# First stage of a hybrid decoder layer: raw operands loaded into the low-part tiles, square sums taken from token-major rows of x

## The chip, the cores and the metric

The kernel runs on the 8 cores of one Trainium2 chip. Each core has a matrix engine (TensorE, called PE in the profile), three engines for element-wise work (VectorE or DVE, ScalarE or ACT, GpSimd or POOL) and an engine that mostly issues transfers (SyncE or SP). The engines run their own instruction streams and meet through semaphores. Every core takes 128 of the 1024 tokens as its own and computes their output rows; there is no exchange between cores. The metric is the device time of the slowest core in microseconds (us).

## The reference

One layer works on x (1024 tokens by 1024 features):

```
xn   = x * rsqrt(mean(x*x, features) + 1e-6) * pre_norm
proj = xn @ w_in            # split into the columns of two head groups
GLA:  q, k, v, low-rank gate input, SiLU gate   -> gated linear attention, RMS norm, times gate
NSA:  q, (k, v) for compressed / selected / window branches, branch gates, SiLU gate
      -> three softmax attentions mixed by sigmoid gates, times gate
h    = x + rms_norm(concat(GLA, NSA) @ w_out)
out  = h + rms_norm((p @ ple_proj) * sigmoid(h @ ple_gate))
```

The change touches only the beginning: the inverse rms of each token, and those projections that are made for all 1024 tokens (selected keys and values with the low-rank gate input, 272 columns, called slc; the inputs of the compressed branch, 256 columns, called cmp; GLA keys and window keys and values, 512 columns, called gla_win).

## The kernel before

Operands are float32. Each one is split into a rounded part ("hi") and the rest ("lo"), and each product is three matmuls (hi by hi, hi by lo, lo by hi). x comes transposed (in_xT): 8 blocks k of 128 features by 1024 tokens. ScalarE makes the hi parts (x also times the pre-norm gain), VectorE the lo part of x, GpSimd the lo parts of the weights.

The order on every engine is written out by hand. For each k SP loads one x block and one w_keys block (1040 columns: slc, gla_win, cmp side by side) into a ring of three stages (`x_raw`, `w_raw`), and waits with load k for the readers of load k - 3. TensorE accumulates over k the cmp projection (banks 0 to 3, 12 matmuls of 512 columns) and tokens 0 to 255 of slc ("slots" 0 and 1, 6 matmuls of 272 columns). Beside this ScalarE squares each raw x block (L1088) and VectorE adds the squares up (L1472) and copies the core's own tokens times the gain (L1481).

Then TensorE sums the squares over partitions with 8 one-column matmuls (L691), VectorE makes means (L1499), GpSimd the power -1/2 (L1379). Nothing can be read out of the slc banks before this, as each read scales by the inverse rms. TensorE goes on with slots 2 and 3 (`slc_unit`, 24 matmuls of 272 columns each), then spreads the inverse rms into rows over all partitions (L700, from two diagonals that VectorE made in L1508), and does slots 4 to 7. ScalarE copies the rows (L1106). VectorE reads each slot (`slc`, L1513 and L1521), and multiplies the cmp banks by the rows (`cmp_in`, L1533, 16 instructions in two groups of 8 with slots 4 and 5 between them). The next projection `gw_unit(0)` needs VectorE's read of slot 6, since it uses the same bank. After that follow the gla_win slots mixed with the projections of the core's own tokens (w_own), whose first two loads SP issues when the stage ring is free.

Of the kernel before, what the change touches and what calls it, by code (L numbers as in the profile page):

```python
# [1959 lines left out]
```

## Time and profile before

| | us |
|---|---|
| median of 3 runs (lowest, highest) | 280.68 (279.85, 281.0) |
| profiled execution: time | 280.43 |
| profiled execution: span of its slowest core (4) | 278.6 |
| spans of the 8 cores | 272.4 to 278.6 |

The span runs from a core's first to its last instruction, so 1.83 us of the profiled execution lie around it. The busy shares of the slowest core are PE 91%, DVE 67%, ACT 54% and POOL 41% over the whole span. A share over the span says little of the stage that is changed, which ends at about 70 us; this stage is read from the timeline and from the stretches below. "Idle before" in square brackets at a row's end is the time that the engine stood still before the instruction, and behind the arrow is what ended it.

### The profile page before, as it was taken

The page shows a single profiled execution, that of the slowest core. Times are in us where ns is not written, and L with a number is a line of the kernel's source. Part 1 is how long each engine was busy: PE and PEld are TensorE (multiplying, and loading weights), DVE is VectorE, ACT ScalarE, POOL GpSimd, SP SyncE. Part 2 cuts the span into 40 slices and gives each one's busy share as a digit, 9 for nine tenths or more (in the row PEclk, how much of TensorE's full clock was granted, in tenths as well). Part 3 has the DMA queues.
Part 4 walks back from the last instruction along what each step waited for, and adds up shares of the span by engine and source line. Part 5 has one row for each costly group of instructions (what it writes and reads, how often), then busy time and mean ns, then how long its engine had stood idle before and what let it go on. Part 6 is the DMA issues. An engine that isn't in the chain of part 4 may idle for free.

```text
span 278.6 us, 3704 instructions; the slowest of 8 cores (272.4 to 278.6 us)
## 1 busy us (share of the span) xinstructions
PE 253.8 (91%) x1399; PEld 209.0 (75%) x1399; DVE 186.5 (67%) x307; ACT 151.7 (54%) x249; POOL 114.5 (41%) x88
## 2 busy tenths in 40 slices
PE   6889788999999997999997999897999989998990
PEld 4667578998988886878996957886888876653690
DVE  1389996678723998348598684487599666457533
ACT  3779750233665974273882357339556573774331
POOL 0499997100704323071233024972410982393000
PEclk9799997799999999999999999999799979999997
DMA  6989941700034340424809932001930299900001
GB/s 120 294 231 306 297 109 44 227 1 0 2 106 161 112 157 0 159 111 151 295 12 276 342 135 75 1 2 46 268 138 2 66 306 286 376 24 0 2 0 75
DMA packets 10662, 37.04 MB, mean 133 GB/s; under 512 B 1378, under 2 KB 2196, under 8 KB 10516
## 3 DMA queue, kind: packets, MB, share of 16 engines
q1 hardware_dynamic: 10644, 36.80, 41.8%
q8 instruction: 11, 0.18, 0.3%
q14 instruction: 7, 0.06, 0.1%
HBM read 36.27 MB, written 0.52 MB: 132 GB/s over the span
## 4 chain that ended last, share of the span: by engine, by line
PE 46%; DVE 15%; ACT 10%; POOL 10%; DMA 9%; issue 7%; SPq 1%; DVEq 0%; POOLq 0%; ACTq 0%
DMA w_raw<-in_w_keys 5%; DMA w_own<-in_w_own 4%; PE psum L963 4%; PE psum L994 3%; POOL w_slc_lo L1369 3%; PE psum L622 3%; POOL w_cmp_lo L1368 3%; PE psum L624 3%; PE psum L623 3%; PE psum L915 3%; PE psum L861 3%; PE psum L793 2%; PE psum L981 2%; PE psum L982 2%; PE psum L949 2%
## 5 line engine op out<-in xcount | busy, mean ns | idle before, releaser
L1395 POOL TENSOR_TENSOR w_own_lo<-w_own,w_own_hi 128x792 fp32r<-128x792 f32 x8 | 21.7, 2715 | 54.2 <-ACT w_own_hi L1159 54.2
L1812 DVE TENSOR_TENSOR pT_lo<-psum,pT_hi 128x512 fp32r<-128x512 f32 (+1 forms) x28 | 19.3, 688 | 16.1 <-ACT pT_hi L1288 16.1
L1288 ACT ACTIVATE pT_hi<-psum 128x512 fp32r<-128x512 f32 (+1 forms) x28 | 16.6, 594 | 13.7 <-PE psum L963 13.7
L622 PE MATMUL psum<-w_gla_win_hi,xT_hi 128*128 128x512 f32 (+1 forms) x64 | 22.7, 354 | 0.7 <-DVE gate_rank L1521 0.7
L624 PE MATMUL psum<-w_gla_win_hi,xT_lo 128*128 128x512 f32 (+1 forms) x64 | 22.4, 350 | 0.0
L623 PE MATMUL psum<-w_gla_win_lo,xT_hi 128*128 128x512 f32 (+1 forms) x64 | 22.4, 349 | 0.0
L1159 ACT ACTIVATE w_own_hi<-w_own 128x1816 fp32r<-128x1816 f32 x8 | 13.7, 1723 | 14.6 <-DMA w_own<-in_w_own 14.6
L1630 DVE TENSOR_TENSOR w_own_lo<-w_own,w_own_hi 128x1024 fp32r<-128x1024 f32 x8 | 10.8, 1351 | 11.4 <-ACT w_own_hi L1159 11.4
L810 PE MATMUL psum<-gla_k_dec_hi,x_tok_hi 128*128 128x256 f32 x56 | 16.2, 290 | 2.0 <-DVE x_tok_lo L1625 2.0
L1092 ACT ACTIVATE slc_keys<-psum,stats 128x256 f32<-128x256 f32 x8 | 3.8, 474 | 23.7 <-PE psum L624 13.5
L1425 POOL TENSOR_TENSOR p_slc<-p_slc,gate_over_sum 128x512 f32<-128x512 f32 x16 | 16.1, 1038 | 0.2
L1368 POOL TENSOR_TENSOR w_cmp_lo<-w_raw,w_cmp_hi 128x256 fp32r<-128x256 f32 x8 | 11.5, 1434 | 11.2 <-ACT w_slc_hi L1079 11.0
L812 PE MATMUL psum<-gla_k_dec_hi,x_tok_lo 128*128 128x256 f32 x56 | 15.8, 282 | 0.0
L811 PE MATMUL psum<-gla_k_dec_lo,x_tok_hi 128*128 128x256 f32 x56 | 15.8, 281 | 0.0
L1487 DVE SCALAR_TENSOR_TENSOR xT_lo<-x_raw,pre_gain,xT_hi 128x1024 fp32r<-128x1024 f32 x7 | 14.8, 2111 | 1.3 <-ACT xT_hi L1076 1.3
L622 PE MATMUL psum<-w_slc_hi,xT_hi 128*128 128x272 f32 x48 | 15.2, 317 | 0.0
L624 PE MATMUL psum<-w_slc_hi,xT_lo 128*128 128x272 f32 x48 | 15.0, 313 | 0.0
L623 PE MATMUL psum<-w_slc_lo,xT_hi 128*128 128x272 f32 x48 | 14.9, 311 | 0.0
L1449 POOL TENSOR_TENSOR w_gate_lo<-w_gate,w_gate_hi 128x1024 fp32r<-128x1024 f32 x4 | 10.8, 2720 | 9.7 <-ACT w_gate_hi L1305 9.7
L622 PEld LDWEIGHTS psum<-w_gla_win_hi,xT_hi 128*128 128x128 f32 x64 | 12.1, 189 | 2.6 <-issue 0.9
L648 PE MATMUL psum<-xT_hi,w_cmp_lo 128*128 128x512 f32 x32 | 9.5, 419 | 4.6 <-POOL w_slc_lo L1369 4.6
L624 PEld LDWEIGHTS psum<-w_gla_win_hi,xT_lo 128*128 128x128 f32 x64 | 12.1, 189 | 1.6
(304 smaller groups left out, 792.3 us busy)
## 6 DMA issues: line engine op xcount, KB each, us to landing
w_own<-in_w_own SPq DMA_DIRECT2D x8, 908.0 KB, 6.1
w_out<-in_w_out SPq DMA_DIRECT2D x8, 512.0 KB, 7.4
w_gate<-in_ple_gate SPq DMA_DIRECT2D x8, 512.0 KB, 15.7
w_raw<-in_w_keys SPq DMA_DIRECT2D x7, 520.0 KB, 6.7
x_raw<-in_xT SPq DMA_DIRECT2D x7, 512.0 KB, 7.4
x_tok<-in_x_tok SPq DMA_DIRECT2D x7, 512.0 KB, 5.7
w_gla_v<-in_w_gla_v SPq DMA_DIRECT2D x1, 2048.0 KB, 13.0
cmp_w<-in_cmp_w SPq DMA_DIRECT2D x1, 2048.0 KB, 17.3
```

Source lines behind the costliest of these rows:

```text
L622: pe.matmul(out, XTh[:, k, ts], wh[:, k, 0:hi], start=first, stop=False)
L623: pe.matmul(out, XTh[:, k, ts], wl[:, k, 0:hi], start=False, stop=False)
L624: return pe.matmul(out, XTl[:, k, ts], wh[:, k, 0:hi], start=False, stop=last)
L810: pe.matmul(out, xh[:, cols], KDh[:, t], start=(t == 0 and dc % 2 == 0), stop=False)
L811: pe.matmul(out, xh[:, cols], KDl[:, t], start=False, stop=False)
L812: mm = pe.matmul(out, xl[:, cols], KDh[:, t], start=False, stop=(t == OWN - 1 and dc % 2 == 1))
L1288: act.activation(PTh[0:w, u % PRING], bank(4 + u % 2)[0:w], ACT.Copy).then_inc(s_phi, 1)
L1368: pool.tensor_tensor(WCl[:, k], WR[b][:, W_KEYS:], WCh[:, k].bitcast(F32), ALU.subtract)
L1395: pool.tensor_tensor(WOWNl[k % 2][:, own], WOWN[k % 2][:, own], WOWNh[k % 2][:, own].bitcast(F32), ALU.subtract).then_inc(s_olp, 1)
L1425: pool.tensor_tensor(x, x, RG[:, n].unsqueeze(2).to_broadcast([P, GRP, w]), ALU.mult).then_inc(s_scl, 1)
L1487: dve.scalar_tensor_tensor(XTl[:, k], XR[b][:], gpre[:, k:k + 1], XTh[:, k].bitcast(F32), ALU.mult, ALU.subtract).then_inc(s_xlo, 1)
L1812: dve.tensor_tensor(PTl[0:w, u % PRING], bank(4 + u % 2)[0:w], PTh[0:w, u % PRING].bitcast(F32), ALU.subtract).then_inc(s_plo, 1)
```

## The change

Raw x, and the raw weights cut into three tensors (in_w_cmp, in_w_slc, in_w_gla_win), are loaded straight to the places where their lo parts will stand; the lo part overwrites its raw operand. There is no stage ring any more, and the loads of the first loop wait only for the load three steps ahead of them. gla_win is not in the first loop: it is loaded, and split by ScalarE and GpSimd, afterwards. The square sums come from token-major rows of x (in_x_tok, 8 loads of 512 KB, loaded here in addition to their later use): ScalarE squares a row tile with an accumulating output, and GpSimd makes the inverse rms of slots 0 to 3 and of slots 4 to 7 apart. The one-column matmuls, the adding up and the means on VectorE are gone. The core's own x comes from a load of its own and is multiplied by GpSimd. The rows of the inverse rms are made behind slot 4 instead of behind slot 3. The matmuls that warm up TensorE are 8 instead of 4.

```diff
-    WARM = 4
+    WARM = 8
-    XR = [sb(f"x_raw{i}", [P, SEQ], F32, at) for i, at in enumerate(stage)]
-    WR = [sb(f"w_raw{i}", [P, W_KEYS + W_CMP], F32, at + 4096) for i, at in enumerate(stage)]
+    XR = sb("x_raw", [P, KD, SEQ], F32, RA + 32 * KB)
+    WSr = sb("w_slc_raw", [P, KD, W_GK], F32, RWK + KD * W_GK * 4)
+    WGr = sb("w_gla_win_raw", [P, KD, W_KEYS - W_GK], F32, RWK + KD * (W_GK + W_KEYS) * 4)
+    WCr = sb("w_cmp_raw", [P, KD, W_CMP], F32, RWC + KD * W_CMP * 4)
+    XSQ = [sb(f"x_rows{t}", [P, DM], F32, (RT_ if t < 4 else RC) + 4096 * (t % 4)) for t in range(SLOTS)]
...
     def _(sp):
+        for k in range(1, KD):
+            b = k % 3
+            if k >= 3:
+                sp.wait_ge(s_xin[b], 16 * (k // 3))
+                sp.wait_ge(s_win[b], w_landed(k - 3))
+            sp.dma_start(XR[:, k], a["xT"][k]).then_inc(s_xin[b], 16)
+            sp.dma_start(WCr[:, k], a["w_cmp"][k]).then_inc(s_win[b], 16)
+            sp.dma_start(WSr[:, k], a["w_slc"][k]).then_inc(s_win[b], 16)
+        sp.dma_start(CT[:], a["consts"]).then_inc(s_const, 16)
+        for n in range(2 * SLOTS):
+            ring, count = landed(n)
+            sp.wait_ge(ring, count - 16)
+            if n < SLOTS:
+                sp.dma_start(XSQ[n][:], a["x_tok"][n]).then_inc(ring, 16)
             else:
+                sp.dma_start(WGr[:, n - SLOTS], a["w_gla_win"][n - SLOTS]).then_inc(ring, 16)
+        sp.wait_ge(s_sq, SLOTS)
+        for k in range(2):
+            sp.dma_start(WOWN[k][:], a["w_own"][k]).then_inc(s_own_in[k], 16)
...
     (TensorE)
-        pe.wait_ge(s_sum, KD - 1)
-        for slot in range(SLOTS):
-            mm = pe.matmul(bank(6)[:, slot:slot + 1], XSUM[:, slot * P:slot * P + P], CT[:, K_ONE:K_ONE + 1],
-                           start=True, stop=True)
         slc_unit(2)
         slc_unit(3)
-        pe.wait_ge(s_diag, 2)
+        slc_unit(4)
         for half in range(2):
             pe.wait_ge(s_slcd, half + 1)
+            pe.wait_ge(s_diag, 2 * half + 2)
...
     (GpSimd)
+        for half in range(2):
+            pool.wait_ge(s_sq, 4 * half + 4)
+            four = slice(4 * half, 4 * half + 4)
+            link(inverse_root(st[:, 2, four], st[:, 0, four], DM, 4))
+            pool.tensor_tensor(st[:, 3, four], st[:, 2, four], st[:, 2, four], ALU.mult).then_inc(s_rms, 1)
+        for k in range(KD):
+            pool.wait_ge(s_wgh, k + 1)
+            pool.tensor_tensor(WGl[:, k], WGr[:, k], WGh[:, k].bitcast(F32), ALU.subtract).then_inc(s_wgl, 1)
...
+        pool.wait_ge(s_xo, 16)
+        pool.tensor_tensor(XO[:], XO[:], gpre[:].unsqueeze(2).to_broadcast([P, KD, P]), ALU.mult).then_inc(s_xog, 1)
...
     (VectorE)
-            dve.tensor_scalar(XO[:, k], XR[b][:, OWN * P:], gpre[:, k:k + 1], None, ALU.mult)
-            if k >= 2:
-                sum_squares(k - 1)
-        sum_squares(KD - 1)
```

A slot from the fourth on still waits on TensorE for VectorE's read of the slot one before (`s_slcd` at least `slot - 1` for slots 4 and 5), as both share the banks. How the instructions stand now is shown at two places.

ScalarE, from the end of the first loop to the copies of the inverse-rms rows, before (`slc_keys` and `slc_values` are the reads of one slot):

```order
L1084 ACTIVATE w_gla_win_hi<-w_raw_61 128x512
L1088 ACTIVATE x_squares_65<-x_raw_58 128x1024 [waits x_squares_summed]
L1092 ACTIVATE slc_keys<-psum,stats 128x256 [waits slc_projected,x_rms_made]
L1094 ACTIVATE slc_values<-psum,stats 128x2x64
L1092 ACTIVATE slc_keys<-psum,stats 128x256 [waits slc_projected]
```

and the same place after the change (`x_rows_69` is the last of the eight row tiles):

```order
L1068 ACTIVATE x_rows_68,stats<-x_rows_68 128x1024 [waits x_raw_in0]
L1068 ACTIVATE x_rows_69,stats<-x_rows_69 128x1024 [waits x_raw_in1]
L1094 ACTIVATE slc_keys<-psum,stats 128x256 [waits slc_projected,x_rms_made]
L1096 ACTIVATE slc_values<-psum,stats 128x2x64
L1094 ACTIVATE slc_keys<-psum,stats 128x256 [waits slc_projected]
L1096 ACTIVATE slc_values<-psum,stats 128x2x64
L1072 ACTIVATE w_gla_win_hi<-w_gla_win_raw 128x512 [waits x_raw_in2]
L1072 ACTIVATE w_gla_win_hi<-w_gla_win_raw 128x512 [waits w_raw_in0]
L1072 ACTIVATE w_gla_win_hi<-w_gla_win_raw 128x512 [waits w_raw_in1]
L1094 ACTIVATE slc_keys<-psum,stats 128x256 [waits slc_projected]
L1096 ACTIVATE slc_values<-psum,stats 128x2x64
```

All eight squares now stand ahead of the first slot read, and three of the gla_win splits stand ahead of the read of slot 2.

VectorE behind its part of the first loop, before:

```order
L1499 TENSOR_SCALAR stats<-psum 128x8 [waits x_sums_made]
L1503 CAST one_rounded<-consts 128x2 [waits consts_in,x_rms_made]
L1504 CAST later_rounded<-consts 128x128
L1505 CAST inv_rms_parts<-stats 128x8
L1506 TENSOR_TENSOR inv_rms_parts<-stats,inv_rms_parts 128x8 [waits dve_chain]
L1508 TENSOR_TENSOR inv_rms_diag_68<-consts,inv_rms_parts 128x1024 [waits dve_chain]
L1508 TENSOR_TENSOR inv_rms_diag_69<-consts,inv_rms_parts 128x1024
L1513 SCALAR_TENSOR_TENSOR slc_values<-psum,stats,slc_values 128x2x64 [waits slc_read_act]
```

and after, from its read of slot 1 on:

```order
L1510 SCALAR_TENSOR_TENSOR slc_values<-psum,stats,slc_values 128x2x64 [waits slc_read_act]
L1518 TENSOR_SCALAR gate_rank<-psum,stats 128x16
L1502 CAST inv_rms_parts<-stats 128x4 [waits x_rms_made]
L1503 TENSOR_TENSOR inv_rms_parts<-stats,inv_rms_parts 128x4 [waits dve_chain]
L1505 TENSOR_TENSOR inv_rms_diag_71<-consts,inv_rms_parts 128x512 [waits dve_chain]
L1505 TENSOR_TENSOR inv_rms_diag_72<-consts,inv_rms_parts 128x512
L1510 SCALAR_TENSOR_TENSOR slc_values<-psum,stats,slc_values 128x2x64 [waits slc_read_act]
L1518 TENSOR_SCALAR gate_rank<-psum,stats 128x16
```

The diagonals of the second half stand between the reads of slots 1 and 2, and wait for the second inverse rms.

## Rows read from the trace of the kernel before

**Rows 1.** The page: its span and the moved GB/s in 40 slices of 7 us.
```profile
span 278.6 us, 3704 instructions; the slowest of 8 cores (272.4 to 278.6 us)
GB/s 120 294 231 306 297 109 44 227 1 0 2 106 161 112 157 0 159 111 151 295 12 276 342 135 75 1 2 46 268 138 2 66 306 286 376 24 0 2 0 75
```
**Rows 2.** Timeline of core 4, one step of the loop: start, us, engine, line, operation [idle before].
```profile
30.67 1.71 POOL L1368 TENSOR_TENSOR w_cmp_lo<-w_raw,w_cmp_hi 128x256 fp32r<-128x256 f32 x1
31.71 1.75 DVE L1472 TENSOR_TENSOR x_square_sums<-x_square_sums,x_squares 128x1024 f32<-128x1024 f32 x1
32.34 1.75 POOL L1369 TENSOR_TENSOR w_slc_lo<-w_raw,w_slc_hi 128x272 fp32r<-128x272 f32 x1
34.06 1.28 POOL L1375 TENSOR_TENSOR w_gla_win_lo<-w_raw,w_gla_win_hi 128x512 fp32r<-128x512 f32 x1
34.10 2.32 DVE L1487 SCALAR_TENSOR_TENSOR xT_lo<-x_raw,pre_gain,xT_hi 128x1024 fp32r<-128x1024 f32 x1
34.14 1.18 PE L648 MATMUL psum<-xT_hi,w_cmp_lo 128*128 128x512 f32 x4 [0.81 <-POOL w_slc_lo L1369]
```
**Rows 3.** The same timeline early, where the two engines do not meet.
```profile
8.64 0.74 POOL L1368 TENSOR_TENSOR w_cmp_lo<-w_raw,w_cmp_hi 128x256 fp32r<-128x256 f32 x1 [8.21 <-ACT w_slc_hi L1079]
11.63 1.28 DVE L1487 SCALAR_TENSOR_TENSOR xT_lo<-x_raw,pre_gain,xT_hi 128x1024 fp32r<-128x1024 f32 x1 [0.89 <-ACT xT_hi L1076]
```
**Rows 4.** The same timeline, TensorE: the first two of a step's three parts.
```profile
30.80 1.09 PE L648 MATMUL psum<-xT_hi,w_cmp_hi 128*128 128x512 f32 x4
31.98 1.09 PE L648 MATMUL psum<-xT_lo,w_cmp_hi 128*128 128x512 f32 x4
```
**Rows 5.** The same timeline, from the last squares to `gw_unit(0)`.
```profile
29.33 1.04 ACT L1088 ACTIVATE x_squares<-x_raw 128x1024 f32<-128x1024 f32 x1
44.71 2.34 PE L691 MATMUL psum<-consts,x_square_sums 128*128 128x1 f32 x16
47.41 1.65 POOL L1379 TENSOR_TENSOR stats<-stats,consts 128x8 f32<-128x8 f32 x1 [1.84 <-DVE stats L1499]
49.37 0.47 ACT L1092 ACTIVATE slc_keys<-psum,stats 128x256 f32<-128x256 f32 x1 [10.17 <-POOL stats L1380]
49.58 0.53 DVE L1505 CAST inv_rms_parts<-stats 128x8 fp32r<-128x8 f32 x1
50.34 2.36 DVE L1508 TENSOR_TENSOR inv_rms_diag<-consts,inv_rms_parts 128x1024 fp32r<-128x1024 f32 x2
55.62 1.08 PE L700 MATMUL psum<-inv_rms_diag,one_rounded 128*128 128x512 f32 x4
56.54 0.29 PE L622 MATMUL psum<-w_slc_hi,xT_hi 128*128 128x272 f32 x1
57.63 4.84 DVE L1533 TENSOR_TENSOR cmp_in<-psum,inv_rms_rows 64x256 f32<-64x256 f32 x8 [0.55 <-ACT inv_rms_rows L1106]
69.49 0.35 PE L622 MATMUL psum<-w_gla_win_hi,xT_hi 128*128 128x256 f32 x1 [0.68 <-DVE gate_rank L1521]
```
**Rows 6.** Stretches of core 4 (last three: clock, DMA share, GB/s), and a landing.
```profile
0.00:10.00 10.00, 6.62 (x16) 4.40 (x17) 2.33 (x5) 4.72 (x7) 1.55 (x6) 0.92 0.72 172
0.00:32.86 32.86, 26.87 (x108) 20.65 (x109) 21.57 (x19) 22.98 (x34) 21.47 (x21) 0.95 0.86 249
222.00:238.00 16.00, 15.15 (x73) 11.09 (x72) 10.06 (x29) 9.25 (x26) 8.77 (x12) 0.89 0.98 306
...
32.86 0.42 ACT L1078 ACTIVATE w_cmp_hi<-w_raw 128x256 fp32r<-128x256 f32 x1 [1.16 <-DMA w_raw<-in_w_keys]
```
**Rows 7.** Stretches of core 4, then of core 0; third from last is TensorE's clock.
```profile
8.00:12.00 4.00, 4.00 (x12) 3.08 (x13) 1.25 (x3) 2.77 (x4) 1.46 (x2) 0.57 0.94 291
46.00:52.00 6.00, 6.00 (x27) 6.00 (x28) 2.90 (x8) 1.35 (x4) 2.65 (x4) 0.50 0.73 198
...
44.00:53.00 9.00, 8.95 (x71) 8.63 (x69) 6.39 (x15) 2.05 (x7) 4.42 (x5) 1.00 0.64 203
```
**Rows 8.** Core 1: its span and clock, and its first matmul of `gw_unit(0)`.
```profile
core 1: 277.6 us, clock 0.986
...
66.97 0.36 PE L622 MATMUL psum<-w_gla_win_hi,xT_hi 128*128 128x256 f32 x1 [0.68 <-DVE gate_rank L1521]
```

More of the change, by code:

```diff
@@ L466, in build_program, with w_landed, landed @@
     GROUPS = ((0, 4), (4, OWN))
+    rings = [*s_xin, *s_win]
+    first_loads = [3, 3, 2, 5, 6, 4]
+    def w_landed(k):
+        return 16 * sum(1 if m == 0 else 2 for m in range(k + 1) if m % 3 == k % 3)
+    def landed(n):
+        return rings[n % 6], 16 * (first_loads[n % 6] + n // 6 + 1)
     def x_place(t):
@@ L703, in _ @@
             mm.then_inc(s_rtb, 1)
-        for slot in range(4, SLOTS):
+        for slot in range(5, SLOTS):
             slc_unit(slot)
@@ L1090, in take_keys @@
+            act.activation(WSh[:, k], WSr[:, k], ACT.Copy).then_inc(s_whi, 1)
+        for t in range(SLOTS):
+            squares(t)
         def take_keys(ps, keys_, values_, slot):
@@ L1101, in _ @@
         act.wait_ge(s_rms, 1)
-        for slot in range(4):
-            slc(slot)
+        slc(0)
+        slc(1)
+        for k in range(3):
+            gla_win_hi(k)
+        slc(2)
+        for k in range(3, 6):
+            gla_win_hi(k)
+        slc(3)
+        gla_win_hi(6)
+        gla_win_hi(7)
+        act.wait_ge(s_rms, 2)
+        slc(4)
         for half in range(2):
@@ L1106, in _ @@
             act.activation(RT[:, half * 512:half * 512 + 512], bank(4 + half), ACT.Copy).then_inc(s_rt, 1)
-        for slot in range(4, SLOTS):
+        for slot in range(5, SLOTS):
             slc(slot)
@@ L1504, in _, with diagonal @@
         dve.tensor_copy(tri_r[:], CT[:, K_TRI:K_TRI + P])
[L1505 to L1510 removed]
+        def diagonal(half):
+            four = slice(4 * half, 4 * half + 4)
+            dve.wait_ge(s_rms, half + 1)
+            link(dve.tensor_copy(rms_parts[:, 0, four], rms[:, four]))
+            link(dve.tensor_tensor(rms_parts[:, 1, four], rms[:, four], rms_parts[:, 0, four].bitcast(F32), ALU.subtract))
+            for part in range(2):
+                dve.tensor_tensor(DR[part][:, four], ident.unsqueeze(1).to_broadcast([P, 4, P]),
+                                  rms_parts[:, part, four].bitcast(F32).unsqueeze(2).to_broadcast([P, 4, P]),
+                                  ALU.mult).then_inc(s_diag, 1)
         def values_lo(ps, values_, slot):
@@ L1569, in gla_win @@
             dve.tensor_scalar(KR[:, slot], ps[:, 0:GK], by, None, ALU.mult).then_inc(s_gwd, 1)
-        for slot in range(4):
-            slc(slot)
+        diagonal(0)
+        slc(0)
+        slc(1)
+        diagonal(1)
+        slc(2)
+        slc(3)
         for n in range(2):
```

143 lines of the change are left out of this document (46 added, 97 removed).

## The prediction

> **What bounds the kernel now.** I read four views of the kernel before. First the page's line of moved bytes [rows 1]: the loads fill the first 35 us and then stop for ten. Then the timeline of one step of the first loop [rows 2], which is to show what TensorE waits for. The step is paced neither by TensorE nor by the loads but by GpSimd and VectorE: TensorE stands still 0.81 us for GpSimd's lo part, GpSimd's three subtractions follow each other without a gap (30.67 to 35.34, 4.67 us), and VectorE's also (its copy of the own tokens, left out there, fills the 0.6 us between). The two slow each other down: 256 columns take GpSimd 0.74 us alone and 1.71 here, 1024 columns VectorE 1.28 alone and 2.32 here [rows 2, 3]. TensorE itself needs 1.18 us for one of a step's three parts (30.80 to 31.98) [rows 4], 3.54 for a step. Third, the timeline from the last squares on [rows 5]: the loop ends at 44.7, the column matmuls take 2.1 us, ScalarE has its inverse rms at 49.37, the rows are spread from 55.62 on, and `gw_unit(0)` begins at 69.49, released by VectorE. So from 55.62 on VectorE's chain of 16 `cmp_in` and the slots between them rules, not TensorE: 69.49 - 55.62 = 13.87 us, and TensorE waits only 0.68 at its end. All later work hangs on `gw_unit(0)`, and nothing behind it is edited but one pair of small VectorE instructions, so I measure the change at that point. Last, the stretches: the loads' rate [rows 6] and TensorE's clock [rows 7].
>
> **The first loop.** It loses GpSimd's 512-column subtraction, VectorE's adding and copy, and the ring. What is left per step is about 1.28 + 0.74 + 0.76 = 2.8 us for both together, even if they take turns, and 512 KB + 264 KB, that is 0.795 MB or 2.6 us at the loads' 0.306 MB/us [rows 6]. TensorE's 3.54 us bound it then. The second block lands near 10 us and is split by 11.6, so the loop ends near 11.6 + 7 x 3.54 = 36.4 instead of 44.7, the column matmuls (2.1 us) fall away, and slots 2 and 3 end at about 36.4 + 2 x 3.07 = 42.5. One slot is 3.07 us: from 56.54 to 69.49 less 0.68 idle, over four [rows 5]. The longer warm-up ends near 7 us and lies under the wait for the second block, so I cost it at nothing; without that cover it would be under 2 us, and the wait below would still hide it.
>
> **What is late next.** Slot 4 may not start before VectorE has read slot 2, that read stands behind the diagonals of the second half, these wait for the second inverse rms, and this for the last square of x rows 4 to 7. ScalarE, too, reads no slot before its eighth square. So the question is when the last row tile lands. SP's order ahead of it: x 4.19 MB, cmp and slc 2.16, constants 0.21, rows 4.19, together 10.76 MB; 4.19 of them are new, and the gla_win weights go behind. Before, 1.72 MB had moved by 10 us; the first x load is now one issue earlier, 0.4 us. A steady backlog moves 0.306 MB/us (16 us of loads of 512 KB) [rows 6]. Between a load's last byte and its reader lie 1.9 us: the seventh weight block is seen at 32.86, by then 0.249 x 32.86 = 8.18 MB had moved, and the queue up to it holds 7.60 [rows 6]. So the last rows land at R = 9.6 + (10.76 - 1.72) / 0.306 + 1.9 = 41.0. With the page's best three slices in a row, 323 on average, it is 39.5; with its second to fifth slice, 282 with the gaps, 43.6 [rows 1]. I take 41.0, since six loads in flight keep the queue filled.
>
> From R to slot 4: the square 1.1; GpSimd's power and product 1.96 (47.41 to 49.37) and a mean of some 0.25; on VectorE the cast 0.53, the rest 0.2, two half diagonals 1.2, the reading of slot 2 0.6 [rows 5]. That is 5.8 us. But GpSimd goes on at once with eight subtractions of 1.28 us, whose operands ScalarE has by then, while VectorE's three subtract and diagonal instructions each have two inputs in SBUF. In the loop such instructions took turns [rows 2]; here each of the three would wait for most of a subtraction, 3.3 us in all. Bounds 0 and 3.9; I take 3.3, as rows 2 show the same pair of engines and kinds. Slot 4 starts at 41.0 + 5.8 + 3.3 = 50.1, and TensorE has stood still for 7.6 us before it.
>
> The Trainium skill (SBUF — State Buffer, "SBUF: two separate sides") calls the port pair of the two engines an exclusive lock held for the whole instruction, and counts a VectorE instruction only if it has two inputs in SBUF or runs in a two-port mode. The durations in rows 2 and 3 agree. By it the reads out of PSUM are free of this, and the 3.3 us stay confined to the diagonals.
>
> TensorE's clock: after an idle stretch of 1.8 us core 4 was granted 0.57 on average from 8 to 12 us, which costs 4 x 0.43 = 1.7 us; after the thin column matmuls it ran at 0.50 (1.2 GHz) from 46 to 52, while core 0 kept 1.00 (2.4 GHz) [rows 7]. After 7.6 us of nothing I charge 1.7 us on every core (bounds 0 and 3). Slot 4 ends at 50.1 + 3.07 + 1.7 = 54.9. The rows come right behind it, against 55.62 before.
>
> **The rest to `gw_unit(0)`.** VectorE's chain is unchanged: 54.9 + 13.9 = 68.8. Moving the rows behind slot 4 leaves TensorE only three slots under it (9.2 + 1 us), so it now idles some 3.6 us instead of 0.68; this costs nothing by itself, but the clock may fall again (0 to 1.7 us, not counted in the value). GpSimd's eight gla_win subtractions end at R + 15, that is 56, and its product of 1024 columns for the own tokens (under 3 us) at about 61: both lie under the chain. w_own 0 and 1 have landed by 57. The small pair moved behind the slots costs VectorE 1.5 us ahead of `w_own_lo`, which had more than 2 us to spare.
>
> **The sum.** On core 4, 68.8 against 69.49: -0.7. But core 4 had paid for a low clock. Core 1 kept its clock and started at 66.97 [rows 8]; it goes to 68.8 as well, +1.8, from 277.6 to 279.4, and is then the slowest. The profiled execution would go from 280.43 to 279.4 + 1.83 = 281.2, with the 0.25 us by which the median lies above it 281.5; I say 281.4, 0.3% over 280.68. The loop's gain of 8 us and the 2 us of column matmuls turn into a wait for 4.19 MB more of loads.
>
> **Rivals.** (a) The rows come earlier or the two engines don't take turns. For it: the page's last loads reach 376 in a slice [rows 1], the pair's instructions are few. Against: the first 34 us of all cores' loads. With R = 39.5 and 1 us for the turns slot 4 starts at 46.3, `gw_unit(0)` at 65.0; against core 1's 66.97 that is -2, against core 4's -4.5: 277 to 279. The Trainium skill (HBM Reference, its lines on effective bandwidth per core) gives each of two cores that stream together about 358 GB/s. By that rate the mechanism is this same rival taken further: R = 36.8, and a time of about 277; the trace shows 306 where the queue is full.
>
> (b) Slower: the row stream lasts longer. The place is the same, R; the 1 KB rows of the cut weights may move slower than the 4 KB rows before, and every us of R is one of the end. At 282 GB/s R is 43.6, `gw_unit(0)` 71.4, the time 284; with the second fall of the clock 285. It is slower by more than 0.5% from R = 42 on, or from R = 41 with the second fall. For it: 231 in the third slice [rows 1]. Against: there the loads waited for the ring.
>
> (c) The edit does what the loop promises: nothing waits for rows 4 to 7, TensorE runs from slot 3 into slot 4 at 42.5, and `gw_unit(0)` starts near 60, a gain of 6 to 9 us, 272 to 275. Against: it needs R at 33, and for 9.04 MB by then a rate of 0.42, which no stretch of rows 1 or 6 shows.
>
> **How the numbers follow.** A measurement can tell about 0.5% (1.4 us) from no change, that is 279.3 to 282.1. My forecast, the wait at slot 4 with a total near the old one, 0.38; (b) 0.34, all slower; (a) 0.24 and (c) 0.04, all faster. The forecast's own range is 279.3 to 282.1. The 8-in-10 range reaches into (a) and (b): 277.3 to 285.0. Faster 0.28, same 0.38, slower 0.34.
>
> **What would show it.** In the profile after: the loop of L656 ends near 36.4 and slots 2 and 3 near 42.5; the last square of a row tile starts near 41; TensorE's first matmul of slot 4 has some 7 us of idle before it, ended by VectorE's `gate_rank`; VectorE's half diagonals read over 1 us each beside `w_gla_win_lo`; the clock is low for some us after; the rows are spread near 55; `gw_unit(0)` starts near 69 on all cores alike, with 3 to 4 us of idle. Wrong would be: a short wait at slot 4 (then (a) or (c)), the last row tile after 42.5 (then (b)), or a wait behind `gw_unit(0)` that before was not there.

## The result, and the profile after

The changed kernel takes 283.5 us (median of 6 runs, 281.96 to 284.07), the kernel before 280.3 in the same comparison: ratio 1.0113, interval 1.0078 to 1.0148. It is slower by 1.1%. Unedited once more, beside other runs of before, it gave 284.0 us, ratio 1.0116 [1.007, 1.0161]. Some executions of every kernel fall into a slower state, in which one half of the chip shows a lower clock; times and ratios here are of the others.

The page of the profiled run (281.96 us; the slices of 7 us answer to [rows 1]):

```profile
span 280.2 us, 3706 instructions; the slowest of 8 cores (273.5 to 280.2 us)
...
PEclk9999998697799999999998899999999999999999
...
GB/s 157 305 306 280 280 318 292 298 58 0 2 60 205 66 202 0 193 75 150 299 17 282 385 71 77 0 2 9 332 109 2 74 294 316 363 4 0 4 0 75
```

The clock's line before was:

```profile
PEclk9799997799999999999999999999799979999997
```

The loads now run on for eight slices without a hole. The clock dips at 42 to 56 us, as before, and anew at 63 to 77 us (the tenth and eleventh slice). The mean span of the eight cores is 277.7 us, before 275.7.

The timeline of core 4 at the place the prediction speaks of (start, us, engine, line, instruction, and in brackets the idle time before it with what ended it; "..." stands for rows left out), ScalarE and GpSimd first, then VectorE with its first half's rows for comparison, then TensorE:

```profile
41.62 1.06 ACT L1068 ACTIVATE x_rows<-x_rows 128x1024 f32<-128x1024 f32 x1 [0.72 <-DMA x_rows<-in_x_tok]
...
43.13 1.02 POOL L1375 TENSOR_TENSOR stats<-stats,consts 128x4 f32<-128x4 f32 x1
44.22 0.20 POOL L1386 TENSOR_TENSOR stats<-stats 128x4 f32<-128x4 f32 x1
44.60 10.80 POOL L1389 TENSOR_TENSOR w_gla_win_lo<-w_gla_win_raw,w_gla_win_hi 128x512 fp32r<-128x512 f32 x8 [0.18 <-ACT w_gla_win_hi L1072]
...
38.04 0.16 DVE L1503 TENSOR_TENSOR inv_rms_parts<-stats,inv_rms_parts 128x4 fp32r<-128x4 f32 x1
38.24 1.29 DVE L1505 TENSOR_TENSOR inv_rms_diag<-consts,inv_rms_parts 128x512 fp32r<-128x512 f32 x2
...
44.66 1.23 DVE L1503 TENSOR_TENSOR inv_rms_parts<-stats,inv_rms_parts 128x4 fp32r<-128x4 f32 x1
45.92 3.39 DVE L1505 TENSOR_TENSOR inv_rms_diag<-consts,inv_rms_parts 128x512 fp32r<-128x512 f32 x2
...
49.77 0.60 PE L630 MATMUL psum<-w_slc_hi,xT_hi 128*128 128x272 f32 x1 [7.46 <-DVE gate_rank L1518]
...
54.56 1.09 PE L700 MATMUL psum<-inv_rms_diag,one_rounded 128*128 128x512 f32 x4
...
67.79 0.55 PE L630 MATMUL psum<-w_gla_win_hi,xT_hi 128*128 128x256 f32 x1 [3.07 <-DVE gate_rank L1518]
...
73.05 1.50 PE L713 MATMUL psum<-consts,gate_rank_parts 128*96 128x128 f32 x8
```

The last row tile's square starts at R = 41.6, TensorE has stood still 7.5 us when slot 4 starts at 49.8, the rows come at 54.6, and `gw_unit(0)` starts at 67.8, against 69.5 before [rows 5]. The same VectorE subtraction and two diagonals take 1.5 us in the first half and 4.6 in the second, where GpSimd subtracts beside them. The turning of the gate ranks (L713, called the ranks below) follows `gw_unit(0)` 5.3 us later; before it did so 2.95 us later on every core.

TensorE's clock in the same stretch (us, busy with instructions, granted clock, DMA share, GB/s):

```profile
46.00:50.00 4.00, 0.23 (x1) 0.59 1.01 310
50.00:54.00 4.00, 4.00 (x20) 0.56 0.93 297
54.00:58.00 4.00, 4.00 (x31) 1.00 0.74 245
...
66.00:70.00 4.00, 2.21 (x10) 0.65 0.00 0
70.00:74.00 4.00, 4.00 (x21) 0.50 0.02 4
74.00:78.00 4.00, 4.00 (x36) 1.00 0.00 0
```

There are two falls to 1.2 GHz, one behind each idle stretch. Over all cores `gw_unit(0)` starts at 67.4 on average (before 67.7), but `own_chunk`, the first projection of the core's own tokens behind the ranks, at 76.1 (before 74.8) and the last eight matmuls at 270.3 (before 268.3). So the 10 us taken out of the loop and the column matmuls are used up at `gw_unit(0)`, and the loss comes behind it, in this profile.

### The profile page after: what moved, and what is told of

Same layout as the page of the kernel before. It is cut to its first block, busy times and chain, and to the rows that moved or that the text cites. A ratio compares the mean times of both kernels' runs of the same rounds, so it can differ in the third digit from the quotient of the medians.

```text
span 280.2 us, 3706 instructions; the slowest of 8 cores (273.5 to 280.2 us)
## 1 busy us (share of the span) xinstructions
PE 250.4 (89%) x1391; PEld 208.3 (74%) x1391; DVE 168.6 (60%) x295; ACT 152.4 (54%) x257; POOL 107.3 (38%) x93
## 4 chain that ended last, share of the span: by engine, by line
PE 38%; DMA 21%; DVE 19%; ACT 10%; issue 8%; SPq 2%; POOL 1%; DVEq 0%; POOLq 0%; ACTq 0%
DMA x_rows<-in_x_tok 6%; DMA w_slc_raw<-in_w_slc 5%; DMA w_own<-in_w_own 4%; DMA w_out<-in_w_out 4%; PE psum L995 3%; PE psum L964 3%; DVE cmp_in L1530 3%; PE psum L862 3%; PE psum L794 2%; DMA x_raw<-in_xT 2%; PE psum L630 2%; PE psum L916 2%; PE psum L632 2%; PE psum L631 2%; PE psum L982 2%
## 5 line engine op out<-in xcount | busy, mean ns | idle before, releaser
L1408 POOL TENSOR_TENSOR w_own_lo<-w_own,w_own_hi 128x792 fp32r<-128x792 f32 x8 | 20.2, 2531 | 44.2 <-ACT w_own_hi L1171 44.2
L630 PE MATMUL psum<-w_gla_win_hi,xT_hi 128*128 128x512 f32 (+1 forms) x64 | 23.7, 371 | 3.1 <-DVE gate_rank L1518 3.1
L1300 ACT ACTIVATE pT_hi<-psum 128x512 fp32r<-128x512 f32 (+1 forms) x28 | 16.6, 592 | 13.2 <-PE psum L964 13.1
L631 PE MATMUL psum<-w_gla_win_lo,xT_hi 128*128 128x512 f32 (+1 forms) x64 | 23.4, 366 | 0.0
L632 PE MATMUL psum<-w_gla_win_hi,xT_lo 128*128 128x512 f32 (+1 forms) x64 | 23.4, 366 | 0.0
L1171 ACT ACTIVATE w_own_hi<-w_own 128x1816 fp32r<-128x1816 f32 x8 | 13.7, 1721 | 13.4 <-DMA w_own<-in_w_own 13.4
L630 PEld LDWEIGHTS psum<-w_gla_win_hi,xT_hi 128*128 128x128 f32 x64 | 13.2, 206 | 5.0 <-issue 3.3
L1490 DVE SCALAR_TENSOR_TENSOR xT_lo<-x_raw,pre_gain,xT_hi 128x1024 fp32r<-128x1024 f32 x7 | 9.4, 1340 | 10.6 <-ACT xT_hi L1085 10.6
L630 PEld LDWEIGHTS psum<-w_slc_hi,xT_hi 128*128 128x128 f32 x48 | 9.9, 206 | 7.7 <-DVE gate_rank L1518 7.7
L1462 POOL TENSOR_TENSOR w_gate_lo<-w_gate,w_gate_hi 128x1024 fp32r<-128x1024 f32 x4 | 10.8, 2718 | 10.4 <-ACT w_gate_hi L1317 10.4
L631 PE MATMUL psum<-w_slc_lo,xT_hi 128*128 128x272 f32 x48 | 14.6, 304 | 0.0
L632 PE MATMUL psum<-w_slc_hi,xT_lo 128*128 128x272 f32 x48 | 14.6, 304 | 0.0
L632 PEld LDWEIGHTS psum<-w_gla_win_hi,xT_lo 128*128 128x128 f32 x64 | 13.2, 206 | 1.6
L631 PEld LDWEIGHTS psum<-w_gla_win_lo,xT_hi 128*128 128x128 f32 x64 | 13.2, 207 | 1.5
L1379 POOL TENSOR_TENSOR w_cmp_lo<-w_cmp_raw,w_cmp_hi 128x256 fp32r<-128x256 f32 x8 | 8.6, 1069 | 14.4 <-ACT w_slc_hi L1088 14.4
## 6 DMA issues: line engine op xcount, KB each, us to landing
w_gla_v<-in_w_gla_v SPq DMA_DIRECT2D x1, 2048.0 KB, 13.2
```

What stands on the lines that cost most here:

```text
L630: pe.matmul(out, XTh[:, k, ts], wh[:, k, 0:hi], start=first, stop=False)
L631: pe.matmul(out, XTh[:, k, ts], wl[:, k, 0:hi], start=False, stop=False)
L632: return pe.matmul(out, XTl[:, k, ts], wh[:, k, 0:hi], start=False, stop=last)
L1171: act.activation(WOWNh[k % 2][:], WOWN[k % 2][:], ACT.Copy).then_inc(s_oh, 1)
L1300: act.activation(PTh[0:w, u % PRING], bank(4 + u % 2)[0:w], ACT.Copy).then_inc(s_phi, 1)
L1408: pool.tensor_tensor(WOWNl[k % 2][:, own], WOWN[k % 2][:, own], WOWNh[k % 2][:, own].bitcast(F32), ALU.subtract).then_inc(s_olp, 1)
```

## The experiments

All ratios are to the kernel before, with their intervals. Since the row stream ends at another time on every core and in every run, events are given as distances from R of the same core, averaged over the eight cores. The spans of the changed kernel's first profile, in these terms: rows R + 13.2, `gw_unit(0)` R + 26.5, ranks R + 30.9, `own_chunk` R + 35.2. "Useless matmuls" write to parts of PSUM that nothing reads.

**The changed kernel again.**

> The changed kernel once more, unedited, for the time R at which the last row tile's square starts. Theory E (the row stream's length varies from run to run, and my R of 41.0 was too low by 1.4 us): R is 42 to 43 on average of the cores, against 41.0 in its first profile and 42.3, 44.1, 42.5, 42.4 in the profiles of four kernels with the same first loads; slot 4 follows R by 8.2 us, the rows by 13.2 and the turning of the ranks by 31.2; ratio 1.011. Theory A (the clock alone made the difference): R is again near 41.0 and the ratio the same 1.011.

Measured: 1.0116 [1.007, 1.0161]; R 42.6 on average, 40.4 to 44.4 by core; rows R + 13.3, ranks R + 31.1. Theory E holds. In this run the cores with the early R have the short spans (core 5 had 40.4, core 2 43.3), though not strictly: core 3 had 44.0 and a span of 278.8. In the first profile the order was looser still, with the earliest R (39.0, core 3) beside a span of 279.5; so R accounts for the average of the cores, and not for each core's end. Two cores of the repeated run:

```profile
core 2: 282.9 us, clock 0.962
...
core 5: 274.1 us, clock 0.969
```

R was 40.98 in the first profile, and 42.6, 42.3, 44.1, 42.5, 42.4 and 43.0 in six others whose work up to R is the same: 42.6 on average of the seven. The first profile was a lucky one; its execution was also the fastest of six. The rate behind it, over 10 to 39 us: 0.304 MB/us on average of the cores there, 0.290 in the repeated run.

**More loads under way.** In pairs, up to 12 instead of 6:

```diff
-        return rings[n % 6], 16 * (first_loads[n % 6] + n // 6 + 1)
+        pair = n // 2
+        return rings[pair % 6], 16 * (first_loads[pair % 6] + 2 * (pair // 6 + 1))
...
-            sp.wait_ge(ring, count - 16)
+            if n % 2 == 0:
+                sp.wait_ge(ring, count - 32)
```

> The changed kernel with its row and w_gla_win loads counted in pairs, so that up to twelve of them and not six are under way. Theory J (the row stream has holes, where SyncE waits for the oldest of six loads: in the repeated run the queues were busy only 0.57 to 0.80 from 25 to 30 us): R is 41 or less on average of the cores instead of 42.6, and the whole follows it, ratio 1.006. Rival K (the cores share the memory's rate and more loads under way change nothing): R 42 to 43, ratio 1.011.

Measured: 1.0108 [1.0067, 1.015], R 42.4. Core 4 from 25 to 30 us, the repeated run first and then this one:

```profile
25.00:30.00 5.00, 5.00 (x28) 4.25 (x27) 1.32 (x2) 1.78 (x3) 1.98 (x3) 1.00 0.57 184
```

```profile
25.00:30.00 5.00, 5.00 (x28) 4.29 (x27) 2.17 (x5) 1.88 (x4) 3.19 (x4) 1.00 1.04 332
```

The hole of theory J is real and goes (0.57 to 1.04 of the queues' time; the rate over 10 to 39 us rises from 0.290 to 0.301), and yet R stays. Rival K's result, though not its reason as written. That the weights behind the rows now share the rate with the last rows would explain it; this was not tested. Nor was what rival (b) of the prediction named, that the 1 KB rows of the cut weights move slower.

**Row tiles 4 to 7 loaded and squared in 128 columns.**

```diff
-                sp.dma_start(XSQ[n][:], a["x_tok"][n]).then_inc(ring, 16)
+                w = DM if n < 4 else P
+                sp.dma_start(XSQ[n][:, 0:w], a["x_tok"][n][:, 0:w]).then_inc(ring, 16)
```

(This leaves out seven eighths of the square sums of tokens 512 to 1023, so the kernel tells something by its time only.)

> The changed kernel with row tiles 4 to 7 loaded and squared in 128 of their 1024 columns, so 1.84 MB less and part of the square sums left out. Theory E (every us of R is one of the end until TensorE is not idle): R falls to about 35 to 36.5, the slots 2 and 3 still end at 42.5, slot 4 starts within 1 us behind them, so 7 us earlier than in the changed kernel, gw_unit(0) near 59 and the whole 7 us faster: ratio 0.987. Rival F (the gain is given back behind, by w_own_lo and the loads, as with the loop's 8 us): gw_unit(0) near 59, own_chunk near 72, ratio 1.00.

Measured: 0.9965 [0.992, 1.0009], 1.5% under the changed kernel where 2.4% was expected. R fell to 37.1 and slot 4 started at 46.5, not at 42.5: from R to slot 4 it now took 9.4 us. VectorE on core 6, where TensorE was free from 42.4, and GpSimd beside it:

```profile
41.04 0.86 DVE L1504 CAST inv_rms_parts<-stats 128x4 fp32r<-128x4 f32 x1
41.94 1.19 DVE L1505 TENSOR_TENSOR inv_rms_parts<-stats,inv_rms_parts 128x4 fp32r<-128x4 f32 x1
43.17 3.39 DVE L1507 TENSOR_TENSOR inv_rms_diag<-consts,inv_rms_parts 128x512 fp32r<-128x512 f32 x2
46.48 0.34 DVE L1512 SCALAR_TENSOR_TENSOR slc_values<-psum,stats,slc_values 128x128 fp32r<-128x128 f32 x1
...
40.58 10.82 POOL L1391 TENSOR_TENSOR w_gla_win_lo<-w_gla_win_raw,w_gla_win_hi 128x512 fp32r<-128x512 f32 x8 [0.20 <-ACT w_gla_win_hi L1074]
```

VectorE reads slot 2 only behind the second half's diagonals, 5.4 us for the cast, the subtraction and the two diagonals, which the first half did in 1.7, and slot 4 waits for that read. So of the 5.5 us that R fell, 4.3 came through at slot 4 and 3.7 at the last matmuls, set against the repeated run. My expectation had left this order out; it is the order, and not the rows alone, that makes TensorE wait.

**GpSimd's subtractions behind the diagonals.**

```diff
+        pool.wait_ge(s_diag, 4)
         for k in range(KD):
             pool.wait_ge(s_wgh, k + 1)
```

> The changed kernel, but GpSimd waits for the fourth half diagonal before its eight subtractions of w_gla_win_lo. Theory A (VectorE and GpSimd take turns): VectorE's subtraction takes 0.16 us instead of 1.23 and its two half diagonals 1.3 instead of 3.4, slot 4 starts 3.2 us earlier (46.6 on core 4, idle 4.3), gw_unit(0) 3 us earlier (64.5 on average), and the whole is 3 us faster, 1.000 of the kernel before. Rival C (the turn-taking only moves): the subtractions, now 3 us later, slow VectorE's cmp_in or end so late that w_own_lo or the moved pair holds gw_unit(0) or own_chunk; then the gain at slot 4 is seen and less than 1 us of it at the end, 1.009.

Measured: 1.0047 [1.0, 1.0094]. Core 4, where R was 43.7:

```profile
46.77 0.16 DVE L1504 TENSOR_TENSOR inv_rms_parts<-stats,inv_rms_parts 128x4 fp32r<-128x4 f32 x1
46.97 1.29 DVE L1506 TENSOR_TENSOR inv_rms_diag<-consts,inv_rms_parts 128x512 fp32r<-128x512 f32 x2
...
48.87 0.59 PE L630 MATMUL psum<-w_slc_hi,xT_hi 128*128 128x272 f32 x1 [5.97 <-DVE gate_rank L1519]
```

Slot 4 at R + 5.15 instead of R + 8.15, rows R + 9.9, `gw_unit(0)` R + 23.2, ranks R + 28.1, `own_chunk` R + 32.5: 3.0 us where 3.2 was expected, 2.7 of them kept at `own_chunk`. Up to there that is theory A. The ratio shows less, 1.0047 where 1.000 was expected: some 1.8 us of the 3. In the profile R is that of the repeated run (42.5), and the last matmuls come 1.9 us earlier than there, so about 1 us is lost behind `own_chunk`; where, was not followed.

**Filling slot 4's wait with useless matmuls.** In front of slot 4:

```diff
+        pe.wait_ge(s_slcd, 2)
+        pe.wait_ge(s_sq, SLOTS)
+        for _ in range(50):
+            pe.matmul(bank(4)[:, 0:256], XTh[:, 0, 0:P], WSh[:, 0, 0:256], start=True, stop=True)
```

> The changed kernel with 50 useless matmuls of 256 columns on TensorE in the wait ahead of slot 4, begun when the last square of the row tiles is made. Theory A (the time behind gw_unit(0) is lost to TensorE's clock after idle stretches): TensorE keeps 1.00, slot 4 starts as before near 49.8 on core 4, the rows come near 53.0 instead of 54.6, gw_unit(0) near 66.2, and the whole is some 1.6 us faster than the changed kernel, 1.005 of the kernel before. Rival B (the loss behind gw_unit(0) comes from the moved pair of VectorE and GpSimd's w_own_lo, not from the clock): slot 4 gains the same, but this says nothing of the rest; the distance from gw_unit(0) to the turning of the gate ranks stays above 4 us in both, since the idle ahead of gw_unit(0) stays near 3.1 us.

Measured: 1.0204 [1.0171, 1.0238], slower still. The filling was badly placed: it had to wait for the reads of slots 0 and 1 (R + 3.0), had 5.2 us left and took at least 6.1; on five cores TensorE had idled 2.9 us or more ahead of it, the clock fell, and it took up to 8.6. Cores 0 and 1, where TensorE had idled 1.7 and 4.1 us:

```profile
44.40 6.26 PE L698 MATMUL psum<-w_slc_hi,xT_hi 128*128 128x256 f32 x50 [1.67 <-DVE gate_rank L1522]
```

```profile
46.41 8.56 PE L698 MATMUL psum<-w_slc_hi,xT_hi 128*128 128x256 f32 x50 [4.09 <-DVE gate_rank L1522]
```

On cores 0, 2 and 7 the rows came at R + 12.1, on the others at R + 13.5 to 14.5. That is not enough for the ratio: on average `own_chunk` comes at R + 35.0, no later than in the changed kernel. But the profile is of the fastest of five executions (283.3 us; the others took 285.6 to 286.7), so what made those longer isn't shown. The run doesn't tell the theories apart.

**Filling the idle time ahead of `gw_unit(0)`.**

```diff
+        pe.wait_ge(s_slcd, 6)
+        pe.wait_ge(s_wgl, KD)
+        for _ in range(22):
+            pe.matmul(bank(6)[:, 0:256], XTh[:, 0, 0:P], WGh[:, 0, 0:256], start=True, stop=True)
         gw_unit(0)
```

> The changed kernel with 22 useless matmuls of 256 columns on TensorE ahead of gw_unit(0), in its 3.1 us of idle. Theory A (second fall of the clock): gw_unit(0) starts where it did (67.4 on average of the cores), the ranks are turned 2.95 us later on all cores instead of 4.2 to 5.3, own_chunk begins some 1.3 us earlier, and the whole is 1.3 to 2 us faster, 1.005 of the kernel before. Rival B (moved pair and w_own_lo): on core 4 the ranks still come late, own_chunk stays 1.3 us late, ratio 1.011.

Measured: 1.0087 [1.0055, 1.012], with R at 44.1, the latest of all profiles. Core 4, its windows below:

```profile
65.30 2.79 PE L769 MATMUL psum<-w_gla_win_hi,xT_hi 128*128 128x256 f32 x22
68.62 0.36 PE L630 MATMUL psum<-w_gla_win_hi,xT_hi 128*128 128x256 f32 x1 [0.53 <-DVE gate_rank L1522]
```

```profile
67.00:69.00 2.00, 1.47 (x13) 1.00 0.00 0
69.00:71.00 2.00, 2.00 (x19) 1.00 0.00 0
```

No second fall: ranks 3.5 us behind `gw_unit(0)` instead of 4.4, `own_chunk` R + 34.2 instead of R + 35.2 to 35.4. It gives 1.0 to 1.2 us where 1.3 to 2 was expected; TensorE now waits some 0.4 us for VectorE's parts of the ranks. Theory A, a little smaller.

**Both fillings, mended.**

```diff
-        slc_unit(3)
+        for k in range(KD):
+            key_unit(bank(6)[:, 0:W_GK], 3, WSh, WSl, W_GK, k, k == 0, k == KD - 1)
+        for made, count, n in ((s_sq, SLOTS - 1, 4), (s_sq, SLOTS, 9), (s_rms, 2, 18)):
+            pe.wait_ge(made, count)
+            for _ in range(n):
+                mm = pe.matmul(bank(6)[:, 272:512], XTh[:, 0, 0:P], WSh[:, 0, 0:240], start=True, stop=True)
+        mm.then_inc(s_slc, 1)
+        pe.wait_ge(s_slcd, 2)
+        pe.wait_ge(s_diag, 3)
+        for _ in range(8):
+            pe.matmul(bank(4)[:, 0:256], XTh[:, 0, 0:P], WSh[:, 0, 0:256], start=True, stop=True)
```

> The changed kernel with useless matmuls in both of TensorE's idle stretches: 39 in the wait ahead of slot 4, given out in four portions as the last squares, the second inverse rms and the first half diagonal are made (slot 3 is handed over behind the third portion, when nobody has yet come to read it), and 22 ahead of gw_unit(0). It corrects the earlier filling, which began only 3 us behind R and took 6.6 us where 5.2 were left. Theory A (the two falls of the clock cost what they do): slot 4 still starts at R + 8.2, the clock stays 1.00, the rows come at R + 11.3 instead of R + 13.2, gw_unit(0) at R + 24.5, the ranks are turned at R + 28 instead of R + 31.2; with the same R 3 us faster than the changed kernel, ratio 1.001. Rival B (the clock costs little): rows at R + 12.5 or later, ranks at R + 30 or later, ratio 1.008 or more.

Measured: 1.0045 [1.0006, 1.0085], with R at 43.0. On six cores the clock held: rows R + 11.35, `gw_unit(0)` R + 24.7, ranks R + 28.2, `own_chunk` R + 32.4. On cores 0 and 4 it fell for slot 4 all the same (rows R + 12.9). Core 1 and then core 0:

```profile
51.00:54.00 3.00, 2.19 (x17) 1.00 1.00 302
```

```profile
51.00:54.00 3.00, 3.00 (x17) 0.59 0.99 259
```

So where both falls are prevented `own_chunk` comes 2.8 to 3.0 us earlier (R + 32.4 against 35.2 and 35.4), as theory A said: 1.9 behind slot 4, some 1 behind `gw_unit(0)`. Here too the ratio shows less of it than expected (1.0045 against 1.001).

**Rows in front of slot 4.** On TensorE (ScalarE's `slc(4)` moves alike):

```diff
-        slc_unit(4)
         for half in range(2):
...
-        for slot in range(5, SLOTS):
+        for slot in range(4, SLOTS):
```

> The changed kernel with the rms rows in front of slot 4 on TensorE and ScalarE. Theory A: rows spread near 51.5 instead of 54.6 on core 4, VectorE's cmp_in chain starts 3.5 us earlier, TensorE has four slots under it and ends them near 65, so gw_unit(0) starts near 65 with under 1 us of idle, and the second fall of the clock goes as well: 4 to 5 us faster than the changed kernel, 0.995 of the kernel before. Rival D (VectorE's chain does not rule here, TensorE does): gw_unit(0) moves by under 1 us, ratio 1.010.

Measured: 0.9963 [0.9932, 0.9993]. `gw_unit(0)` R + 23.4 instead of R + 26.5, ranks 2.95 us behind it on every core, `own_chunk` R + 30.6, 4.8 us earlier. Core 4 (R = 42.0):

```profile
49.84 1.19 PE L699 MATMUL psum<-inv_rms_diag,one_rounded 128*128 128x512 f32 x2 [4.29 <-DVE inv_rms_diag L1503]
...
65.41 0.35 PE L630 MATMUL psum<-w_gla_win_hi,xT_hi 128*128 128x256 f32 x1 [0.69 <-DVE gate_rank L1516]
```

TensorE's fourth slot fills the 3 us under VectorE's chain. Theory A; this one edit of the change, taken back, removes the whole loss.

**Slots 2 to 5 freed of the last rows.**

```diff
-        for t in range(SLOTS):
+        for t in range(4):
             squares(t)
...
         slc(1)
-        for k in range(3):
-            gla_win_hi(k)
+        squares(4)
+        squares(5)
         slc(2)
-        for k in range(3, 6):
-            gla_win_hi(k)
+        squares(6)
+        squares(7)
         slc(3)
```

(ScalarE; the w_gla_win halves follow behind `slc(3)`. VectorE's `diagonal(1)` goes behind `slc(3)`, and TensorE does slot 5, ScalarE reads it, ahead of the rows.)

> The changed kernel, reordered: ScalarE and VectorE read slots 0 and 1 ahead of the squares of row tiles 4 and 5, slot 2 ahead of 6 and 7, and slot 3 behind them, VectorE makes the second half's diagonals behind these reads, and TensorE computes slot 5 in front of the rms rows. Nothing in slots 2 to 5 needs the last rows then. Theory G (TensorE's 7 us wait at slot 4 comes from the order of ScalarE and VectorE, not from the rows as such): slot 4 starts near 42.5 with under 1.5 us of idle, slot 5 ends near 48.7, the rows come at R + 7.8 (near 50) and not at R + 13.2, gw_unit(0) 5 us earlier than in the changed kernel; 3.5 to 5 us faster, ratio 0.995; TensorE then idles some 5 us before gw_unit(0) and the clock falls there. Rival H (the reads of PSUM between the squares only push R or the rms back by as much): rows at R + 10 or later, ratio 1.005.

Measured: 1.0019 [0.9975, 1.0064], R 43.3. Core 4 (R = 44.35):

```profile
44.03 0.39 PE L630 MATMUL psum<-w_slc_hi,xT_hi 128*128 128x272 f32 x1 [1.24 <-DVE gate_rank L1520]
53.30 0.70 PE L701 MATMUL psum<-inv_rms_diag,one_rounded 128*128 128x512 f32 x2 [2.50 <-DVE inv_rms_diag L1507]
65.90 0.55 PE L630 MATMUL psum<-w_gla_win_hi,xT_hi 128*128 128x256 f32 x1 [4.33 <-DVE gate_rank L1520]
```

Slot 4 starts with 1.2 us of idle here, and on six cores 0.3 us ahead of the last square. `gw_unit(0)` R + 21.6, 4.9 us earlier as theory G said; the second half of the rows comes at R + 8.9, 1.1 later than said, because VectorE's cast, subtraction and diagonals take 5.9 us beside GpSimd. `own_chunk` R + 30.8, 4.6 us earlier.

R, however, has another meaning here. ScalarE of the same core:

```profile
39.39 0.48 ACT L1095 ACTIVATE slc_keys<-psum,stats 128x256 f32<-128x256 f32 x1 [1.79 <-POOL stats L1388]
...
44.35 1.08 ACT L1069 ACTIVATE x_rows<-x_rows 128x1024 f32<-128x1024 f32 x1
```

The last square has no idle before it, on any core: its row tile is already there, and R follows from ScalarE's own order, which waits 1.8 us for the first inverse rms and reads slots between the squares. That is part of rival H. Counted from the span's start `own_chunk` comes at 74.0, 4.0 us earlier than in the repeated run. The same holds for R in the three kernels below, but for one core of the next.

**And slots 6 and 7 read ahead of the second `cmp_in`**, with `gw_unit(1)` in front of `turn_rank()`.

```diff
-                for slot in range(4, 6):
+                for slot in range(4, SLOTS):
...
         gw_unit(0)
-        turn_rank()
         gw_unit(1)
+        turn_rank()
```

> The same reordering, and VectorE reads slots 6 and 7 ahead of the second eight cmp_in, with TensorE doing gw_unit(1) before it turns the ranks. Theory G: gw_unit(0) starts near R + 17 (59 to 60) with little idle, own_chunk near 70 instead of 76, held by w_own_hi on ScalarE and w_own_lo on GpSimd; 6 to 8 us faster than the changed kernel, ratio 0.985. Rival F (given back behind): own_chunk starts at 75 or later, since w_own_lo, the log of the decay or cmp_in comes late, and the ratio is that of the run before it, 0.995.

Measured: 0.9865 [0.982, 0.9911]. `gw_unit(0)` R + 16.9, `own_chunk` R + 26.1, 9 us earlier than in the changed kernel (8.5 counted from the span's start, 69.5 against 78.0 in the repeated run). What now holds the ranks on core 2 is VectorE's second `cmp_in`:

```profile
53.12 0.69 PE L701 MATMUL psum<-inv_rms_diag,one_rounded 128*128 128x512 f32 x2 [2.50 <-DVE inv_rms_diag L1507]
...
68.24 1.05 PE L714 MATMUL psum<-consts,gate_rank_parts 128*96 128x128 f32 x8 [1.11 <-DVE gate_rank_parts L1588]
```

Theory G. **GpSimd later in that kernel** (the one line of above):

> The reordering with slots 6 and 7 read ahead of the second cmp_in, and GpSimd's w_gla_win_lo behind the fourth half diagonal. Theory G: VectorE's cast, subtraction and diagonals take 1.6 us instead of 5.8, the second half of the rms rows comes at R + 6.5 instead of R + 9, the first cmp_in 2.5 us earlier; gw_unit(0) is then held by GpSimd's eight subtractions and starts at R + 15.8 instead of 17, own_chunk 1.5 us earlier than without; 1 to 1.5 us faster than that kernel, ratio 0.982. Rival C (the turn-taking only moves): the subtractions, now beside cmp_in, end 1 us later than VectorE is gained, ratio 0.987 or more.

Measured: 0.984 [0.9738, 0.9942]; VectorE's part is short again (core 2), GpSimd's ends at R + 14.6 instead of R + 13.7 (core 5 of the kernel without):

```profile
47.72 0.16 DVE L1506 TENSOR_TENSOR inv_rms_parts<-stats,inv_rms_parts 128x4 fp32r<-128x4 f32 x1
47.91 1.29 DVE L1508 TENSOR_TENSOR inv_rms_diag<-consts,inv_rms_parts 128x512 fp32r<-128x512 f32 x2
...
49.29 10.01 POOL L1392 TENSOR_TENSOR w_gla_win_lo<-w_gla_win_raw,w_gla_win_hi 128x512 fp32r<-128x512 f32 x8 [1.81 <-DVE inv_rms_diag L1508]
```

`gw_unit(0)` R + 15.4, `own_chunk` R + 25.1: 1.0 us earlier than without. The ratio alone doesn't separate it from the kernel without, the trace does. **With the loads in pairs too:**

> The reordering, GpSimd's w_gla_win_lo behind the diagonals, and the loads in pairs, all together. By theories G and J: R near 41, own_chunk near 66, ratio 0.977. By rival K: the same as the kernel without the pairs, 0.982.

Measured: 0.9841 [0.9777, 0.9904], 276.3 us, R 43.1, `own_chunk` R + 24.5. The ratio is rival K's, but since the last square waits for no load here, this run says little on the row stream. The last three are the fastest kernels of the study, 1.3 to 1.6% under the kernel before and some 2.5% under the changed one.

## Why the prediction came out as it did

The time, 283.5, lies in the range of 277.3 to 285.0, but not in the likeliest case ("same", 279.3 to 282.1): it is rival (b)'s, slower, which named a later R and the second fall of the clock. The step that failed is the one behind `gw_unit(0)`: the second fall was left out of the value, and it cost 1.5 to 1.7 us on average. R was too early as well, by 1.6, but the terms behind it were too large by 1.3 and nearly made up for it, which is luck. Point by point:

- **The loop.** Right: TensorE-bound, it ended at 36.3 on core 4 (said 36.4), and slots 2 and 3 at 42.3 (42.5).
- **R.** The place was right, the size was a miss. The profile after happened to show what was said (41.0 on average; 41.6 on core 4), but seven profiles give 42.6. The mis-sized term is the rate: 0.306 MB/us came from one stretch of one core [rows 6], whereas 0.290 was the average of the cores over the row stream in the repeated run, and (10.76 - 1.82)/0.290 + 10 + 1.9 gives 42.7 for its 42.6. Why the rate is 0.290 in one run and 0.304 in another stays open. The bounds (39.5 to 43.6) held all but one of the seven averages. The Trainium skill (HBM Reference, "Specifications (TRN2)") gives about 358 GB/s to each of two cores that stream together. With eight cores loading, 283 to 304 was measured over 29 us, as averages of the cores in five runs; the rival taken from that figure (R = 36.8) didn't occur.
- **From R to slot 4.** The mechanism was right, the size 0.9 too large: 5.8 + 3.3 said, 8.15 measured on every core of the changed kernel, 5.15 with GpSimd out of the way. The 3.3 us of turn-taking are 3.0. The pure chain is shorter than said by 0.7, since the power of 4 columns takes 1.02 us and the product 0.20. The Trainium skill (SBUF — State Buffer, "SBUF: two separate sides") calls the port pair of VectorE and GpSimd an exclusive lock, held for a whole instruction; 0.16 us against 1.23 and 1.29 against 3.39 agree. The turn-taking was not confined to the diagonals: the cast ahead of them, 0.17 us alone, took 0.86 and 1.24 where GpSimd was already at work (core 6 with the narrow rows, core 4 with the slots read early).
- **First fall of the clock.** Right: 1.7 charged, 1.9 measured by filling.
- **VectorE's chain to `gw_unit(0)`.** Said 13.9, measured 13.2; TensorE idle there 3.05 to 3.10 us on every core of the first profile (said 3.6). From R to `gw_unit(0)` the prediction adds up 27.8 us, and 26.5 was measured. So `gw_unit(0)`, said to start at 68.8, starts at 69.1 on average in the repeated run, where R is 42.6, and at 67.4 in the first profile; before, the average was 67.7.
- **Second fall.** The step that failed. The prediction named it (0 to 1.7 us) and left it out of the value. It came on every core. The distance from `gw_unit(0)` to the ranks, 2.95 us before, is 4.2 to 4.4 us on seven cores of the first profile and 5.3 on core 4 (4.6 on average in the repeated run); the filling takes 0.9 to 1.1 us of it away. How much it costs depends on when the clock comes back. Core 4's row for 70 to 74 us, further up, has 0.50 throughout; core 0 in the same four microseconds:

```profile
70.00:74.00 4.00, 4.00 (x32) 0.83 0.01 4
```

- **Behind `gw_unit(0)`.** "Nothing behind it is edited" held only for the code. On all eight cores VectorE's two casts of the ranks are held up by GpSimd's `w_own_lo` (2.9 us for the two, before 0.36). In the changed kernel this costs nothing, since TensorE, slowed by its clock, comes to the ranks without a wait; with the filling it makes the wait of 0.4 us. The moved pair itself cost nothing that the trace shows.

In numbers: 281.4, plus 0.3 for `gw_unit(0)` (69.1 against 68.8), plus 1.7 for the longer way from there to the ranks (4.6 against 2.95) gives 283.4, against 283.5 and 284.0 measured. This reckons with the averages of the cores, while the time is the slowest core's, so it is an estimate.

**What stays open.** At the stage of the key sums TensorE waits 2 us for `x_tok_lo`, before and after, and the clock then falls or not: core 4 after, core 4 before, core 1 before:

```profile
152.00:155.00 3.00, 3.00 (x19) 0.58 1.01 332
```

```profile
152.00:155.00 3.00, 3.00 (x28) 1.00 1.02 283
```

```profile
152.00:155.00 3.00, 3.00 (x20) 0.68 1.08 292
```

A fall costs some 1.5 us. It came on 2 of 8 cores before, on 8 in the first profile after and on 5 in the repeated one. With one profile of before, I can't say whether the change makes it more frequent; it may add some 1 us to the changed kernel's mean. Why R differs between cores of one run, by 1.8 to 4.5 us, is open as well; with the loads in pairs it still differed by 2.8.

## What to carry to other kernels

When a gain in an engine-bound loop makes the kernel wait for loads, take the load rate from all cores and several stretches, not from the best steady one, and remember that the slowest core counts: the end moves with the spread. If an idle stretch of TensorE grows, count the clock's fall behind it as a term, not as a footnote; better, put real work there, as one slot in front of or behind the rows decided 4.8 us at `own_chunk` here. And ask which reads truly need the late data: slots 2 and 3 needed only the first half's rms, but stood behind the second half's in ScalarE's and VectorE's order.
